# Two-layer diffusion backbone with gathered experts: sample tiles first, the prompt tile last

## The diff under test

The samples' layer 0 mixer and routing are emitted alone up to the first sample tile's routing, and the sample tiles are summed first in both layers. The prompt's layer 0 mixer and routing and both halves of layer 1's modulation are taken beside the sample tiles of layer 0, with one piece per 8 rows in both U and V (before: 8 or 4 for U, 4 for V). The samples' layer 1 mixer is taken beside the prompt's layer 0 tile, the prompt's layer 1 mixer beside the samples' layer 1 tiles, and the prompt's layer 1 tile comes last. The two waits that count finished tiles, and the one that counts staged indices, follow the new order.

```diff
--- before.py
+++ after.py
@@ -61,6 +61,7 @@
 POOL_WINDOWS = (2, 4, 8, 16)
 BANKS = 6
 PROMPT, SAMPLE = [0], [1, 2, 3, 4]
+ORDER = SAMPLE + PROMPT
 
 
 class Count:
@@ -1331,7 +1332,7 @@
             for part in parts:
                 if part != parts[0]:
 
-                    while tiles_summed[0] < NT:
+                    while tiles_summed[0] < len(SAMPLE):
                         yield
                     hT_ready = yield from modulate(1, 0, tiles, I["norm_mix"], part)
                 places = [t - tiles[0] for t in part]
@@ -1708,7 +1709,7 @@
                 v = nc.vector
 
                 if l:
-                    dve.wait_ge(staged, (t + 1) * 2 * ROUNDS)
+                    dve.wait_ge(staged, (ORDER.index(t) + 1) * 2 * ROUNDS)
                 link(dve, dve_did, v.tensor_scalar(e1f, e1f, 128.0, float(l * EXPERTS), ALU.mult, ALU.add))
                 link(dve, dve_did, v.tensor_tensor(e1f, e1f, e2f, ALU.add))
                 link(dve, dve_did, v.tensor_copy(expert[:, t], e1f))
@@ -1968,62 +1969,57 @@
             tiles_summed[0] += 1
 
 
-        def prompt0():
-            yield from mixer0(PROMPT)
-            yield from prepare_experts(0, PROMPT)
-            yield from route(0, 0, 0, 1)
-
         def sample0():
             yield from mixer0(SAMPLE)
             yield from prepare_experts(0, SAMPLE)
             for n, t in enumerate(SAMPLE):
                 yield from route(0, t, n, 4)
 
-        def prompt1():
+        def prompt0():
+            yield from mixer0(PROMPT)
+            yield from prepare_experts(0, PROMPT)
+            yield from route(0, 0, 0, 1)
             for which in range(2):
                 yield from ada(1, which)
-            yield from mixer1(PROMPT, [PROMPT])
-            yield from prepare_experts(1, PROMPT)
-            yield from route(1, 0, 0, 1)
 
         def sample1():
 
-            while tiles_summed[0] < NT - 1:
+            while tiles_summed[0] < len(SAMPLE) - 1:
                 yield
             yield from mixer1(SAMPLE, [SAMPLE[:-1], SAMPLE[-1:]])
             yield from prepare_experts(1, SAMPLE)
             for n, t in enumerate(SAMPLE):
                 yield from route(1, t, n, 4)
 
+        def prompt1():
+            yield from mixer1(PROMPT, [PROMPT])
+            yield from prepare_experts(1, PROMPT)
+            yield from route(1, 0, 0, 1)
+
         def then(*gens):
             for g in gens:
                 yield from g
-        for _ in prompt0():
-            pass
-        beside = then(sample0(), prompt1(), sample1())
+        beside = then(sample0(), prompt0(), sample1(), prompt1())
+        while (0, SAMPLE[0]) not in routed:
+            next(beside)
+        for t in SAMPLE:
+            experts(0, t, beside, lambda: 8, lambda: 8)
         experts(0, 0, beside, lambda: pace[0], lambda: 2)
         for t in SAMPLE:
-
-            experts(0, t, beside, lambda: 4 if (0, SAMPLE[-1]) in routed else 8, lambda: 4)
-        while (1, 0) not in routed:
-            next(beside)
-        experts(1, 0, beside, lambda: pace[0], lambda: 2)
-        st = group("prompt_out")
+            experts(1, t, beside, lambda: 8, lambda: 8)
+        st = group("sample_out")
 
         @block.sync
         def _(sp):
             sp.wait_ge(*dve_did.now())
-            sp.dma_start(O["y_prompt"][0], x[:, 0, :]).then_inc(*st.up())
-        while (1, 4) not in routed and (1, 1) not in routed:
-            next(beside)
-        for t in SAMPLE:
-            experts(1, t, beside, lambda: HK, lambda: RING)
-        st2 = group("sample_out")
+            sp.dma_start(O["y_sample"][0].rearrange("(t p) d -> p t d", p=P), x[:, 1:5, :]).then_inc(*st.up())
+        experts(1, 0, beside, lambda: HK, lambda: RING)
+        st2 = group("prompt_out")
 
         @block.sync
         def _(sp):
             sp.wait_ge(*dve_did.now())
-            sp.dma_start(O["y_sample"][0].rearrange("(t p) d -> p t d", p=P), x[:, 1:5, :]).then_inc(*st2.up())
+            sp.dma_start(O["y_prompt"][0], x[:, 0, :]).then_inc(*st2.up())
             sp.wait_ge(*st.now())
             sp.wait_ge(*st2.now())
```

## The program it belongs to

```python
def peer(h, w_q, sub_keys, u_tab, v_tab):
    q = (x @ w_q).reshape(t, PEER_HEADS, 2, PEER_DK_HALF)
    s = jnp.einsum('thcd,hckd->thck', q, sub_keys)
    s1, i1 = lax.top_k(s[:, :, 0], PEER_TOPK)
    s2, i2 = lax.top_k(s[:, :, 1], PEER_TOPK)
    ...
    best, pos = lax.top_k(cand, PEER_TOPK)
    idx = jnp.take_along_axis(cidx, pos, axis=-1)
    gate = jax.nn.softmax(best, axis=-1)
    a = jax.nn.gelu(jnp.einsum('td,thkd->thk', xc, jnp.take(u_tab, ic, axis=0)))
    return jnp.einsum('thk,thkd->td', gc * a, jnp.take(v_tab, ic, axis=0))

def trunk_layer(x, l, mod, P, rope, cache):
    shift_m, scale_m, gate_m, shift_f, scale_f, gate_f = jnp.split(mod, 6, axis=-1)
    h = rms_norm(x, P['norm_mix'][l]) * (1.0 + scale_m) + shift_m
    o, st = even_mixer(h, ...) if l % 2 == 0 else odd_mixer(h, ...)
    x = x + gate_m * o
    h = rms_norm(x, P['norm_ffn'][l]) * (1.0 + scale_f) + shift_f
    return x + gate_f * peer(h, ...), st
```

## Baseline

| | before |
|---|---|
| median of 3 runs | 5953.69 us |
| profiled execution | 5960.5 us span |
| TensorE / VectorE / GpSimd busy | 46% / 59% / 53% |
| moved | 1543.67 MB, mean 259 GB/s |
| of it by indirect gathers | 1342.34 MB |

### One profiled run, no edit

How to read it: one execution, slowest core, us unless ns; L and a number is a source line. 1 busy time by engine, 2 the same in 40 slices (tenths; PEclk the granted TensorE clock), 3 DMA queues, 4 the chain that set the end, 5 groups by cost and what they waited for, 6 DMA issues and landing times.

```text
span 5960.5 us, 37467 instructions
## 1 busy us (share of the span) xinstructions
PE 2762.7 (46%) x7984; PEld 1261.7 (21%) x7999; DVE 3514.5 (59%) x6779; ACT 655.5 (11%) x1644; POOL 3165.8 (53%) x2884
## 2 busy tenths in 40 slices
PE   7755545578503572470264164588305306216126
PEld 1343223233201111140022022343102102002002
DVE  6023565762499744558645746833677777775664
ACT  1111111230001000110010011211001001001001
POOL 0000315550177654556775776742277777777776
PEclk9767668798757886795696597698658759659569
DMA  5243546782188896898897898865389899999899
GB/s 207 81 122 111 206 96 250 249 271 76 61 300 289 281 338 231 301 333 272 315 340 287 301 341 302 311 232 210 129 307 330 302 322 327 312 324 329 305 324 333
DMA packets 462311, 1543.67 MB, mean 259 GB/s; under 512 B 48604, under 2 KB 62044, under 8 KB 457772
## 3 DMA queue, kind: packets, MB, share of 16 engines
q0 software_dynamic: 368640, 1342.34, 64.1%
q1 hardware_dynamic: 93512, 199.50, 9.9%
HBM read 1529.38 MB, written 12.29 MB: 259 GB/s over the span
## 4 chain that ended last, share of the span: by engine, by line
PE 25%; DMA 23%; DVE 20%; issue 15%; POOL 14%; ACT 1%; POOLq 1%; SPq 1%; DVEq 1%; ACTq 0%
POOL arena L1764 13%; DMA arena<-in_peer_v_dram,arena 9%; DVE arena L1806 6%; DMA arena<-in_peer_u_dram,arena 6%; PE ps L1610 4%; PE ps L1883 3%; PE ps L1884 3%; DMA arena<-in_ada_w_dram 3%; PE ps L661 3%; PE ps L771 2%; DVE arena L1895 2%; PE ps L313 2%; DMA arena<-in_odd_w_in_dram 2%; PE ps L810 2%; DMA arena<-in_peer_w_q_dram 1%
## 5 line engine op out<-in xcount | busy, mean ns | idle before, releaser
L1764 POOL DMA_INDIRECT arena<-in_peer_u_dram,arena x1280 | 1590.6, 1243 | 929.7 <-DVE arena L1806 438.6
L1764 POOL DMA_INDIRECT arena<-in_peer_v_dram,arena x1280 | 1401.9, 1095 | 849.4 <-PE ps L1884 301.6
L1806 DVE CUSTOM_DVE_ANT_0 arena<-arena 128x1024 f32<-128x1024 f32 x1280 | 1546.8, 1225 | 471.5 <-DMA arena<-in_peer_u_dram,arena 429.6
L1883 PE MATMUL ps<-arena 128*128 128x512 f32 x1280 | 750.4, 670 | 2076.8 <-ACT arena L1876 1591.1
L1895 DVE SCALAR_TENSOR_TENSOR arena<-arena 128x1024 f32<-128x1024 f32 x640 | 822.7, 1285 | 801.4 <-DMA arena<-in_peer_v_dram,arena 612.6
L1883 PEld LDWEIGHTS ps<-arena 128*128 128x128 f32 x1280 | 210.4, 200 | 2517.9 <-issue 1275.3
L1757 POOL COPY arena<-arena 128x8 uint32 (+1 forms) x320 | 173.3, 541 | 998.6 <-DVE arena L1730 997.3
L1884 PE MATMUL ps<-arena 128*128 128x512 f32 x1280 | 692.9, 624 | 0.0
L1876 ACT ACTIVATE arena<-arena 128x128 f32<-128x128 f32 x640 | 249.4, 401 | 1147.8 <-PE ps L1884 1145.8
L1884 PEld LDWEIGHTS ps<-arena 128*128 128x128 f32 x1280 | 257.4, 201 | 333.9 <-issue 333.9
L1610 PE MATMUL ps<-arena 128*128 128x128 f32 (+1 forms) x1024 | 291.6, 444 | 55.8 <-DMA arena<-in_peer_w_q_dram 55.8
(11 more groups left out here) (230 smaller groups left out, 2610.5 us busy)
## 6 DMA issues: line engine op xcount, KB each, us to landing
arena<-in_ada_w_dram SPq DMA_DIRECT2D x24, 2048.0 KB, 11.1
arena<-in_peer_w_q_dram SPq DMA_DIRECT2D x16, 2048.0 KB, 13.6
arena<-in_peer_u_dram,arena POOLq DMA_INDIRECT x1280, 6.0
arena<-in_peer_v_dram,arena POOLq DMA_INDIRECT x1280, 6.0
arena<-in_even_w_in_dram SPq DMA_DIRECT2D x8, 2048.0 KB, 13.7
arena<-mod_rows SPq DMA_DIRECT2D x8, 1536.0 KB, 6.6
arena<-in_odd_w_in_dram SPq DMA_DIRECT2D x6, 2048.0 KB, 19.3
arena<-s_in SPq DMA_DIRECT2D x4, 2048.0 KB, 10.3
```

The lines of the kernel that those rows point to most:

```text
L1764: nc.gpsimd.indirect_dma_start(out=ring[:, j, :], out_offset=None, in_=table, in_offset=bass.IndirectOffsetOnAxis(ap=islot[:, parity, j:j ...
L1806: nc.vector.tensor_tensor_reduce(ring[:, j, :], ring[:, j, :], h[:, t, :], 1.0, 0.0, ALU.mult, ALU.add, kept).then_inc(u_used, 1)
L1883: nc.tensor.matmul(ps[:, BANKS], diag[:, q % DIAGS], ring[:, j, 0:512], start=False, stop=False)
```

## A guess before measuring

The prediction took a stream of 2,560 row gathers as the bound: time until the first gather plus what holds the stream up. Its terms, -177 - 20 + 60 + 235 + 90 = +188, gave about 6140 us, shaded to 6120, range 5960 to 6260.

## On the chip

New time over old: 1.0101, so slower.

| | before | after |
|---|---|---|
| median of 12 runs each | 5959.75 us | 6023.51 us |
| lowest to highest | 5943.08 to 5991.39 us | 5987.4 to 6045.02 us |
| ratio | | 1.0101, 95% interval 1.0078 to 1.0125 |
| profiled span | 5960.5 us | 6039.3 us |

The kernel became 1.0% slower.

A forecast was written before the change was run, and what follows sets the result against it.

The forecast's parts named there:

- The prompt tile's stretch grows by 235: Stretch of the prompt's layer 0 tile: 125 us for layer 1's modulation plus 110 for three tiles' modulation and projections, +235.
- 149 pieces against 132, +60: After the layer 0 sample tiles: they take 132 of some 149 pieces, so the prompt's routing finishes without gathers, +60 us.
- The last four sample tiles, +90: Layer 1 sample tiles, 1676.00 us before: they now carry the prompt's layer 1 chain, adding 90 us.
- the last tile, +419: End of the kernel: the prompt's layer 1 tile stands alone there, adding 419 us.
- The sample tiles start at 1025: Start: the samples' chain alone takes 820 us, about 170 less, so sample tiles start at 1025 us, 596 earlier.
- About 1950 for the layer 0 sample tiles, so -20: Layer 0 sample tiles, 1971.00 us before: a like load, one piece per 8 rows, about 1950 us, -20.
- start and last tile together: Sample tiles starting 596 us earlier, against the prompt's layer 1 tile alone at the end, +419: net -177 us.
- The rival: Pieces every 8 rows hide behind gathers: layer 0 sample tiles 430 us each, near 5820 us; faster by over 0.5%: 0.14.

## Afterwards

### Why the prediction had the direction and missed the size

The forecast was 6120 us (5960 to 6260), 188 us slower by its sum; the kernel took 6023.51 us, 64 us slower than before.

**The main cause of the outcome.** The time is that of a stream of row gathers: 128 U rows, then 128 V rows per token for each tile of 128 tokens. Other work (mixers, routing, modulation) is cut into pieces and taken in at fixed places beside the rows. In the new order, with a piece per 8 rows, the four layer 0 sample tiles have 132 such places, and 149 pieces must be done before the prompt tile can start. So the end of the prompt's routing comes after them, and layer 1's modulation and the first part of the samples' layer 1 mixer behind it: 66 us with no gathers, then a stretch of 894 us where it had been 692, in which GpSimd waited 281.8 us at one time for a routing. With one piece per 4 V rows instead of per 8, and nothing else changed, 66 + 894 became 680 us, the tiles went from 1809 to 1964, and the kernel took 5909.63 us, 0.99 of before. So the new order lost to the old kernel by having too few places for its pieces.

The change joins two things, the order and the rarer pieces, and their effects do not add. The old order, whose 134 pieces nearly fit into 132 places, took 5891.65 us with a piece per 8 rows, the fastest of all these kernels and 69 less than with its old rates (4 V rows, 8 or 4 U rows); in the new order a piece per 8 V rows instead of 4 cost 114 us. Put the other way, the reordering cost 132 us at a piece per 8 rows, and at a piece per 4 V rows the new order was 51 us faster than before (there the U rates differ too: 8 against 8 or 4). These are differences of medians from two sessions, in which before took 5959.75 and 5960.41 us.

**"The prompt tile's stretch grows by 235."** Right in kind, near in size: +202. The step had 125 for the modulation and 110 for the samples' projections. The modulation ran there from 2983.3 to 3125.3 us, 142 us; with it moved ahead of the prompt's chain the stretch was 116 us shorter.

**"149 pieces against 132, +60."** Right: 66 us, with 141 matmul records in it, the rest of the prompt's scores and routing.

**"The last four sample tiles, +90"** and **"the last tile, +419."** Right: +94 and 403.

**"The sample tiles start at 1025."** They started at 1094. The step took 170 us off the samples' layer 0 chain for the rows that it no longer shares engines with; alone the chain took 889 us against 991, so 102 was due. With the old order kept and only the prompt's tile moved behind that chain, the chain took 870 us and the tile 389 more. The two had taken 991 together, so the overlap had hidden 268 of the tile's 389 us.

**"About 1950 for the layer 0 sample tiles, so -20."** This is the step that failed: they took 1809, -162. The step held the time where it was because the prompt's chain is a load like the one it replaces, and gave no price to the rarer pieces. The load was alike in number, 1866 matmul records against 1868. The rarer pieces are worth some 101 of the 162 us by the profiled runs: the old order with a piece per 8 rows everywhere, and 1867 records, took 1870 us there. Before, 114 of the 134 pieces were crowded into the first two tiles (the second took 591 us, with 897 matmul records), and the third, with next to none, took 434. Spread over four tiles, the second took 514 and the third 436. Over the four tiles GpSimd's wait for the dot products of U rows fell from 177.5 to 33.3 us and that for the V rows on VectorE from 90.5 to 20.8, while that for the V rows on TensorE rose from 78.4 to 208.7. U and V rates changed together in that run, so their shares stay open. Of the other 61 us, the 1870 to 1809 between the two orders at the same rate, 49 go with the modulation: put back beside these tiles in the new order, in place of 14 pieces of the prompt's chain, it took them to 1858 us. So the load was not wholly alike either. The last 12 us stay open. The new order with one piece per 4 V rows took 1964 us, close to the forecast 1950, but by luck: those tiles carried 2388 records, the modulation and the first projections on top.

The five terms, forecast and measured: start and last tile together -177 and -124, layer 0 tiles -20 and -162, the stretch without gathers +60 and +66, the prompt tile's stretch +235 and +202, layer 1 tiles +90 and +94: +188 and +76. Of the 112 us between them 142 are the layer 0 tiles and 33 the prompt tile's stretch; 53 go the other way for the start, 6 and 4 for the two small ones. That the start's miss hid part of the tiles' is luck. Shading the sum down to 6120 helped a little and rested on nothing. The rival, under which the pieces hide and the time falls to 5820, was half right: the layer 0 tiles did come near its price (452 us each, it had 430), but layer 1's took 442 us each where it kept 419, and the sample tiles started 69 us later than it had them.

### What to carry to other kernels

Where side work is woven into a main stream at fixed places, count the places and the pieces first, and see that what must be ready at the next join fits. Then set the rate as low as still fits, so that the pieces are spread and not crowded: here the same list of pieces cost the four tiles 101 us less when it was spread over all of them. A piece left over costs most of its length where little remains to hide it. When a change alters order and rate together, run each with and without the other: here neither effect had the same sign in both places.

### What the runs showed of the hardware

The modulation of a layer is the same 12 loads of 2 MB and 192 matmul records everywhere, and its length differed with what ran beside it. That of layer 0, with no gathers beside it, lasted from 18.3 to 131.8 us, 113.5 us, at a mean DMA share of 0.57. That of layer 1 took 142.0 us in the prompt tile's stretch of after (DMA share 0.75 meanwhile), 161.5 us beside the sample tiles of before (0.86), 188.9 us beside those of the new order with one piece per 4 V rows (1.01), and 192.3 us with the modulation put first (0.95), whose lines are these:

```profile
L314 PE MATMUL ps<-arena x192: 591/592/1061, 1729.8 to 1922.1; 128*2 128x512 f32 x192
...
  DMA arena<-in_ada_w_dram: 213.8, 5
```

The last line is TensorE's idle time before these instructions that ended with a weight load. The spacing of the pieces is in these lengths too, so they are no clean measure of what sharing the DMA engines costs. The Trainium skill, "Trainium Kernel Development and Optimization", Key Constraints, says that transfers issued from SyncE, ScalarE and GpSimd run on the same 16 DMA engines and interleave. The lengths agree with it, without proving it: the modulation's loads, issued on SyncE's queue, took 113.5 us without gathers and 142.0 to 192.3 us beside gathers that GpSimd issued.

A gather of 512 KB landed a median of 6.0 us after its issue before the change. By the fit for GpSimd's transfers in the Trainium skill, "DMA: Bandwidth & Descriptors", Anatomy of one DMA, an estimate for that size is 2.0 + 1.2 = 3.2 us. The trace's value is for gathers in a stream, issued 1.24 us apart at the closest and a median of 1.39 us apart, so several were in flight at once; it is the one to use here.
